# Value products of an attention stage: from 65 columns of the whole array to 64 columns in two halves

## The chip, the cores and the metric

The kernel runs on one core of one Trainium2 chip. The metric is the device time of one execution in microseconds (us), median of three runs.

## What is computed

One transformer layer on 2048 tokens, in float32: a projection of 1024 columns to 33 blocks of 128, five kinds of attention on heads of 64 columns, an output projection and a gated feed-forward part. The change lies in the attention. For each of its heads the reference does this, with another mask per kind:

```python
s = jnp.where(mask, s + bias, -jnp.inf)
m = jnp.max(s, axis=-1)
p = jnp.exp(s - m[..., None])
den = jnp.sum(p, axis=-1)
o = jnp.einsum('ngrbqk,nbkgd->nbqgrd', p, vb.astype(jnp.float32))
o = (o / den.transpose(0, 3, 4, 1, 2)[..., None]).reshape(n, L, G, R, hd)
```

## The kernel before

`attend` (from L847) works through 36 units, one per head and kind: 12 of kind b (dilated windows, three spacings called folds: 1, 4 and 16), 6 of kind k (compressed keys), 6 of kind c (a short window with a sink), and 6 pairs of w (a window of 512) and s (selected blocks, up to the whole past). A unit has 16 tiles of 128 queries, so there are 576 steps n, one tile each. The first 18 units are k and b, then come the c units, then w and s in turn. A tile attends to 1 or 2 key blocks of 128 (b, c), up to 5 (w) or up to 16 (s).

Each engine has its own loop over n, written out by hand; semaphores tie them. For a tile:

- TensorE (`scores`, L1254) multiplies queries and keys into `s_ps` in pieces of up to 512 columns, two products each (L1292, L1293). It does so some tiles ahead of the rest, as far as buffers allow.
- VectorE (`bias`, L1454) adds the bias table, writes the tile's scores to SBUF and keeps the row's extreme in `negm` (L1483, L1487).
- ScalarE (`weigh`, L1394) takes the exponential in place (L1399).
- TensorE (`turn`, L1295) transposes the weights, block by block, into `t_ps` (L1304); ScalarE and VectorE copy four blocks at a time to `turned_w` (`take`, L1371, copies on L1389).
- TensorE (`weigh_values`, L1308) multiplies, for a group g of four tiles, each key block's values by the turned weights of all the tiles that see it: 128 to 512 moving columns per product, all summed in one bank, `ot_ps` (L1329). The stationary values have 64 columns and a column of ones, 65 in all, so that row 64 of `ot_ps` is the sum of the weights. Kind k has 97 columns.
- ScalarE copies `ot_ps` to `ot` (`take_out`, L1402, L1407), TensorE turns it back in four transposes into `on_ps` (`turn_out`, L1334, L1342), and VectorE divides by the sum and scales (`finish`, L1490). In the w and s units GpSimd adds the scaled rows to those already there (`add_rows`, L1222, L1232).

A group's values are multiplied in the first three of the four steps n = 4g+5 to 4g+8 (`values_in`, L940), its result is copied by ScalarE at step 4g+8 and turned back at step 4g+9. In a step the TensorE loop (L1354 to L1368) goes through the pieces of scores that are due; after each come some transposes of the step's tile, and then a share of the values:

```python
a, z = (start + (end - start) * y // len(some) for y in (x, x + 1))
if z > a:
    weigh_values(g, a, z)
```

`value_steps` (L934) gives a group's products: a key block and the tiles that see it. All groups but those of kind k have 726 products: 216 with one tile (128 moving columns), 234 with two, 66 with three, 210 with four. Each float32 product stands in the profile as two records of the same shape.

The selection in the k units also uses `turn_choice` (L1345), four transposes on 32 columns (L1351), eight times in all.

Of the kernel before, what the change touches and what calls it, by code (L numbers as in the profile page):

```python
# [1 line left out]

# [7 lines left out]
ACT = mybir.ActivationFunctionType  # L10
ALU = mybir.AluOpType
AX = mybir.AxisListType

P = 128
# [3 lines left out]
NT = T // P  # L18
HD = 64
# [827 lines left out]
def attend(nc, idt, z_hi, z_lo, v_heads, gates, bias_b, bias_c, bias_s, bias_w, own_block, sinks, cmp_bias, pick_bias,  # L847
# [100 lines left out]
    pick_batch = {batch["pick"]: b for b, batch in enumerate(batches) if "pick" in batch}  # L948
    steps = {"b": 1, "c": 2, "w": 2, "s": 2, "k": 5}
    links = [sum(steps[kind[x // 4]] - (kind[x // 4] == "k" and units[x // 4].h % R == 0) for x in range(g))  # L950
# [12 lines left out]
    with ExitStack() as ctx:  # L963
# [3 lines left out]
        peak = sb("peak", [P, 8, 4])  # L967
        negm = sb("negm", [P, 32])
# [9 lines left out]
        shares = sb("shares", [P, 4, NS])  # L978
        add = sb("add", [P, 4, HD])
        pt = sb("pt", [P, 2, 12, HD + 2])  # L980
# [33 lines left out]
        oh_in = [sem("oh_in0"), sem("oh_in1")]  # L1014
        zeroed = sem("zeroed")
        scored = sem("scored")
        biased = sem("biased")
# [32 lines left out]
        def out_width(g):  # L1050
            return HD + 1 + (NS if kind[g // 4] == "k" else 0)

# [14 lines left out]
        def _(sp):  # L1067
# [68 lines left out]
            for u in range(NU):  # L1136
# [22 lines left out]
                for n, x in far_at.after.get(u, []):  # L1159
                    sp.dma_start(far[:], bias_s[units[x].h]).then_inc(far_in, 16)  # L1160
                sp.wait_ge(summed, 4 * u + 4)
                for n, x in kv_at.after.get(u, []):
# [19 lines left out]
        def _(pool):  # L1182
# [70 lines left out]
        def _(pe):  # L1253
# [54 lines left out]
            def weigh_values(g, a, z):  # L1308
# [3 lines left out]
                if a == 0:  # L1312
                    for e in range(2):
                        last = max([x["count"] for x in batches[:group_batch[g] + 1] if x["eng"] == e], default=0)
                        if last:
                            pe.wait_ge(taken[e], last)
                    if g:
                        pe.wait_ge(ot_taken, g)
                    if g % 4 == 0 and unit.kind != "k":
                        pe.wait_ge(v_in[s], v_count[kv_at.of_unit[u]])  # L1320
                blocks = value_steps(g)
                for x in range(a, z):
                    kb, has = blocks[x]
                    first, step = unit.place(has[0], kb), NT if unit.chosen else max(unit.back, 1)
# [46 lines left out]
        def take(eng, e, some):  # L1371
            for b in some:
# [12 lines left out]
                if g >= 2:  # L1385
                    eng.wait_ge(summed, g - 1)
                out = turned_w[:, g % 2, batch["place"]:batch["place"] + count, :]
# [5 lines left out]
        def _(act):  # L1393
            def weigh(n):  # L1394
                if len(units[n // NT].cuts(n % NT)) > 1:
                    act.wait_ge(peaked, tops[n])
                else:
                    act.wait_ge(biased, piece0[n + 1])
                act.activation(weights(n), weights(n), ACT.Exp, bias=negm[:, n % 32:n % 32 + 1], scale=-1.0)\  # L1399
                   .then_inc(weighed, 1)  # L1400

            def take_out(g):  # L1402
                act.wait_ge(summed, g + 1)
                if g:
# [37 lines left out]
        @blk.vector  # L1442
        def _(dve):
            def gates_and_sinks():
                dve.wait_ge(sink_in, 16)
# [44 lines left out]
            def finish(g):  # L1490
                u, on = g // 4, on_ps[:, :, 0:HD + 1]
                unit, n = units[u], out_at.of_unit[u]
# [8 lines left out]
                if unit.kind == "b":  # L1501
                    dve.tensor_copy(rows[:, :, HD + 1:HD + 2], negm[:, (4 * g) % 32:(4 * g) % 32 + 4].unsqueeze(2))\
                       .then_inc(chain, 1)
                    dve.wait_ge(chain, at + 1)
                    dve.tensor_copy(rows[:, :, 0:HD + 1], on).then_inc(out_done, 1)
                elif unit.kind == "k":
# [15 lines left out]
                elif unit.kind == "c":  # L1522
                    es_at = (4 * g) % 8
                    dve.wait_ge(es_done, g - 4 * kind.index("c") + 1)
                    dve.tensor_tensor(coef[:].unsqueeze(2), on[:, :, HD:HD + 1], es[:, es_at:es_at + 4].unsqueeze(2),
                                      ALU.add).then_inc(chain, 1)
                    dve.wait_ge(chain, at + 1)
                    dve.reciprocal(coef[:], coef[:]).then_inc(chain, 1)
                    dve.wait_ge(chain, at + 2)
                    dve.tensor_tensor(rows[:, :, 0:HD], on[:, :, 0:HD], coef[:].unsqueeze(2).to_broadcast([P, 4, HD]),  # L1530
                                      ALU.mult).then_inc(out_done, 1)
                else:
                    column = 3 * unit.h + (2 if unit.kind == "w" else 1)
                    dve.reciprocal(coef[:].unsqueeze(2), on[:, :, HD:HD + 1]).then_inc(chain, 1)
                    dve.wait_ge(chain, at + 1)
# [802 lines left out]
```

## Time and profile before

| | |
|---|---|
| time, median of 3 runs | 3460.95 us (3460.68 to 3462.28) |
| span of the profiled execution | 3458.5 us |
| TensorE busy | 3367.9 us (97%) |
| VectorE, ScalarE, GpSimd busy | 1387.8, 1161.9, 570.3 us (40%, 34%, 16%) |
| attention | about 806 to 1782 us of the span |
| costliest line there | L1329, the value products |

The page lists no time of its own for the profiled execution. The runs stand 2.2 to 3.8 us above its span, so its time is taken as the span and about 2.5 us around it, which is the median.

How to read it: a record's time on TensorE is modelled at its end, so the busy time of a line, a union of records, says less than the distance from one start to the next. What counts below are starts of neighbouring groups in the timeline.

### The profile page before, as it was taken

How to read it: one execution, taken by the hardware profiler on the slowest of the kernel's cores; microseconds unless marked ns; L12 is line 12 of the kernel's file. 1: busy time of each engine (PE TensorE's matmuls, PEld its weight loads, DVE VectorE, ACT ScalarE, POOL GpSimd, SP SyncE). 2: the span in 40 equal slices, each digit the busy share in tenths (PEclk: the TensorE clock that was granted, in tenths of full speed). 3: DMA queues.
4: the chain of work that ended last, by engine and by line, in shares of the span. 5: the costliest groups of instructions: out<-in, count | busy, mean ns of one | idle time of the engine just before them, and what ended most of it. 6: DMA issues, size and time to landing. Idle time of an engine off the chain costs nothing. (4 is left out here: it accounts for less than half of the span.)

```text
span 3458.5 us, 45539 instructions
## 1 busy us (share of the span) xinstructions
PE 3367.9 (97%) x16630; PEld 2713.9 (78%) x16630; DVE 1387.8 (40%) x3841; ACT 1161.9 (34%) x1979; POOL 570.3 (16%) x503
## 2 busy tenths in 40 slices
PE   8999999998998999999999999999999999999998
PEld 6888888887777866666668878888888788888887
DVE  5111101106766766666655444403440244115421
ACT  5111111115666755554543333302330233113310
POOL 1566655430000013232010000000000000000000
PEclk9999999999999999999999999999999999999999
DMA  5789975567879722332227775566556655665553
GB/s 191 271 314 325 327 253 198 207 215 180 199 187 227 170 72 74 74 87 56 70 74 215 233 277 194 204 234 235 192 194 243 232 195 195 243 233 202 192 192 141
DMA packets 299253, 676.04 MB, mean 195 GB/s; under 512 B 99392, under 2 KB 154944, under 8 KB 284864
## 3 DMA queue, kind: packets, MB, share of 16 engines
q1 hardware_dynamic: 265344, 517.80, 47.1%
q0 software_dynamic: 33696, 155.40, 12.5%
q8 instruction: 134, 2.20, 0.3%
q14 instruction: 79, 0.65, 0.1%
HBM read 495.93 MB, written 185.57 MB: 197 GB/s over the span
## 5 line engine op out<-in xcount | busy, mean ns | idle before, releaser
L1329 PE MATMUL a_ot_ps<-a_turned_w,vs 128*65 128x256 f32 (+3 forms) x1452 | 449.7, 421 | 1.1 <-issue 1.1
L542 PE MATMUL z_banks<-h_hi,z_w_hi 128*128 128x512 f32 x972 | 381.2, 392 | 0.0
L542 PE MATMUL z_banks<-h_hi,z_w_lo 128*128 128x512 f32 x972 | 378.4, 389 | 0.0
L1611 PE MATMUL banks<-low,f_own 128*128 128x512 f32 x1344 | 313.2, 392 | 11.0 <-DMA f_own<-f_lo 6.1
L1611 PEld LDWEIGHTS banks<-low,f_own 128*128 128x128 f32 x1344 | 254.8, 190 | 65.3 <-issue 12.1
L1399 ACT ACTIVATE w_small<-w_small,a_negm 128x128 f32<-128x128 f32 (+3 forms) x510 | 246.7, 518 | 158.2 <-DVE a_negm L1483 94.0
L1329 PEld LDWEIGHTS a_ot_ps<-a_turned_w,vs 128*65 128x65 f32 x1452 | 179.8, 139 | 82.8 <-issue 70.3
L1483 DVE CUSTOM_DVE_ANT_0 w_small<-a_s_ps,near 128x128 f32<-128x128 f32 (+2 forms) x456 | 169.2, 394 | 166.9 <-PE a_s_ps L1293 143.8
L1304 PE MATMUL a_t_ps<-idt,w_small 128*128 128x128 f32 x1092 | 212.8, 278 | 0.0
L542 PEld LDWEIGHTS z_banks<-h_hi,z_w_hi 128*128 128x128 f32 x972 | 182.7, 188 | 36.8
L542 PEld LDWEIGHTS z_banks<-h_hi,z_w_lo 128*128 128x128 f32 x972 | 182.6, 188 | 36.9
L322 ACT ACTIVATE st_hi<-z_banks 128x512 fp32r<-128x512 f32 (+1 forms) x100 | 59.8, 598 | 443.9 <-PE z_banks L542 319.7
L460 DVE TENSOR_TENSOR st_lo<-z_banks,st_hi 128x512 fp32r<-128x512 f32 x76 | 52.3, 692 | 384.1 <-ACT st_hi L322 307.8
L1389 ACT ACTIVATE a_turned_w<-a_t_ps 128x512 f32<-128x512 f32 (+3 forms) x255 | 138.7, 549 | 200.5 <-PE a_t_ps L1304 200.1
L2148 DVE SCALAR_TENSOR_TENSOR f_acc<-banks,vk,f_gp 128x1024 f32<-128x1024 f32 x16 | 20.5, 1284 | 450.2 <-POOL vk L1980 450.2
L542 PE MATMUL z_banks<-h_lo,z_w_hi 128*128 128x512 f32 x488 | 190.0, 389 | 0.0
L542 PE MATMUL z_banks<-low,z_w_hi 128*128 128x512 f32 x484 | 188.7, 390 | 0.0
L1292 PE MATMUL a_s_ps<-low 128*128 128x512 f32 (+3 forms) x384 | 185.4, 486 | 0.7 <-DVE a_negm L1483 0.3
L2088 ACT ACTIVATE f_u<-banks 128x512 f32<-128x512 f32 x176 | 105.1, 597 | 226.2 <-PE banks L1611 226.2
L1611 PE MATMUL banks<-low,k_hi 128*128 128x512 f32 x768 | 179.4, 389 | 0.0
L1611 PE MATMUL banks<-low,k_lo 128*128 128x512 f32 x768 | 179.3, 389 | 0.0
L2125 DVE COPY f_u<-f_halo 128x2 f32<-128x2 f32 x176 | 29.9, 170 | 357.2 <-ACT f_u L2088 343.7
(256 smaller groups left out, 6723.5 us busy)
## 6 DMA issues: line engine op xcount, KB each, us to landing
f_own<-f_hi SPq DMA_DIRECT2D x88, 512.0 KB, 3.7
f_own<-f_lo SPq DMA_DIRECT2D x88, 512.0 KB, 4.6
z_xs<-in_w_ffn POOLq DMA_DIRECT2D x33, 1024.0 KB, 8.2
f_hi<-z_v_hi POOLq DMA_DIRECT2D x33, 1024.0 KB, 5.1
f_lo<-z_xs POOLq DMA_DIRECT2D x33, 1024.0 KB, 5.9
low<-z_hi SPq DMA_DIRECT2D x48, 512.0 KB, 7.3
k_hi<-f_hi SPq DMA_DIRECT2D x44, 512.0 KB, 3.6
k_hi<-f_lo SPq DMA_DIRECT2D x44, 512.0 KB, 4.5
```

The lines of the kernel that those rows point to most:

```text
L322: act.activation(out.bitcast(F32) if is_value(j) else out, bank, ACT.Copy).then_inc(zhi_done, 1)
L460: dve.tensor_tensor(low, bank, high, ALU.subtract).then_inc(zlo_done, 1)
L542: last = pe.matmul(banks[:, 4 * k + n, :], w[:, k, c, :], h[c][:, tok], start=(c == order[0] and q == 0), stop=(c == DC - 1 and q == 2))
L1292: pe.matmul(out, query, hi[:, start + a:start + z], start=True, stop=False)
L1304: ins = pe.transpose(t_ps[:, b % TB, i, :], weights(n)[:, x * P:(x + 1) * P], idt[:])
L1329: last = pe.matmul(ot_ps[0:out_width(g), at:at + count * P], values, rows, start=(x == 0), stop=(x == len(blocks) - 1), skip_group_check=True)
L1389: ins = eng.activation(out, src, ACT.Copy) if e == 0 else eng.tensor_copy(out, src)
L1399: act.activation(weights(n), weights(n), ACT.Exp, bias=negm[:, n % 32:n % 32 + 1], scale=-1.0)\
L1483: dve.tensor_tensor_reduce(weights(n)[:, a:z], s_ps[:, c % SB, 0:z - a], table[:, at + a:at + z], -0.125, floor, ALU.add, ALU.min, low).th ...
L1611: last = pe.matmul(out, w[:, c * P:(c + 1) * P], rows[:, c, :], start=(c == 0 and x == 0), stop=(c == DC - 1 and x == 2))
L2088: act.activation(u[:, k, b, 2:QT + 2], banks[:, 2 * k + b, :], ACT.Copy).then_inc(u_done, 1)
L2125: dve.tensor_copy(u[:, k, b, 0:2], halo[:, b, j, :]).then_inc(edge_done, 1)
```

## The change

Values are multiplied on 64 columns, without the column of ones. Products of even key blocks write partitions 0 to 63 of `ot_ps` and use the first half of the array's columns; those of odd key blocks write partitions 64 to 127 and use the second half. `value_steps` lets the two kinds alternate. Where a tile sees no block of one parity, a product with a tile of zeros (`blank`) fills its columns, so that all 128 partitions hold sums. That makes 828 products: 318 with one tile, 102 of them blank, and 234, 66 and 210 with two, three and four. Group and third stay as they were, but a step's values now come in one run, after the last piece of scores and its transposes. Kind k stays on 97 columns.

The sum of the weights comes from the exponential instead, as its accumulated output, into `dens` beside `negm` in one tile. `turn_out` turns 128 partitions instead of 65, and `finish` adds the two halves: with a reduction over pairs (b, c), or by scaling both halves and having GpSimd add twice (w, s).

```diff
@@ value_steps @@
-        return [(kb, [t for t, kbs in mine if kb in kbs]) for kb in sorted({kb for _, kbs in mine for kb in kbs})]
+        every = [(kb, [t for t, kbs in mine if kb in kbs]) for kb in sorted({kb for _, kbs in mine for kb in kbs})]
+        if unit.kind == "k":
+            return [(kb, has, None) for kb, has in every]
+        halves = []
+        for half in range(2):
+            some = [(kb, has, half) for kb, has in every if kb % 2 == half]
+            bare = [t for t, kbs in mine if all(kb % 2 != half for kb in kbs)]
+            halves.append(some + [(None, [t], half) for t in bare])
+        return [step for pair in zip_longest(*halves) for step in pair if step is not None]
...
-        ot = sb("ot", [HD + 1 + NS, 512])
+        ot = sb("ot", [P, 512])
...
-            return HD + 1 + (NS if kind[g // 4] == "k" else 0)
+            return HD + 1 + NS if kind[g // 4] == "k" else 2 * HD
@@ add_rows, GpSimd @@
-                pool.tensor_tensor(rows, rows, add[:], ALU.add).then_inc(out_done, 1)
+                pool.tensor_tensor(rows, rows, add[:, :, 0:HD], ALU.add).then_inc(upper_added, 1)
+                pool.wait_ge(upper_added, g - late + 1)
+                pool.tensor_tensor(rows, rows, add[:, :, HD:2 * HD], ALU.add).then_inc(out_done, 1)
@@ weigh_values, TensorE @@
-                    values = vk[:, unit.h // R, :] if unit.kind == "k" else vs[:, s, unit.row(kb), :]
-                    last = pe.matmul(ot_ps[0:out_width(g), at:at + count * P], values, rows,
-                                     start=(x == 0), stop=(x == len(blocks) - 1), skip_group_check=True)
-                if z == len(blocks):
-                    last.then_inc(summed, 1)
+                    if half is None:
+                        values, lines = vk[:, unit.h // R, :], slice(0, out_width(g))
+                    else:
+                        values, lines = vs[:, s, unit.row(shown), 0:HD], slice(half * HD, (half + 1) * HD)
+                    if kb is None:
+                        values = blank[:]
+                    mine = [y for y, block in enumerate(blocks) if block[2] == half]
+                    ins = pe.matmul(ot_ps[lines, at:at + count * P], values, rows,
+                                    start=(x == mine[0]), stop=(x == mine[-1]), skip_group_check=True)
+                    if x == mine[-1]:
+                        ins.then_inc(summed, 1)
@@ the loop over steps, TensorE @@
-                    a, z = (start + (end - start) * y // len(some) for y in (x, x + 1))
-                    if z > a:
-                        weigh_values(g, a, z)
+                    if x == len(some) - 1 and end > start:
+                        weigh_values(g, start, end)
@@ weigh, ScalarE @@
-                act.activation(weights(n), weights(n), ACT.Exp, bias=negm[:, n % 32:n % 32 + 1], scale=-1.0)\
-                   .then_inc(weighed, 1)
+                total = dens[:, n % 32:n % 32 + 1] if kind[n // NT] != "k" else None
+                act.activation(weights(n), weights(n), ACT.Exp, bias=negm[:, n % 32:n % 32 + 1], scale=-1.0,
+                               accum_out=total).then_inc(weighed, 1)
@@ finish, VectorE: kinds b, c, then w and s @@
+                halves = on_ps[:].rearrange("p i (h d) -> p i d h", h=2)
...
-                    dve.tensor_copy(rows[:, :, 0:HD + 1], on).then_inc(out_done, 1)
+                    dve.tensor_reduce(rows[:, :, 0:HD], halves, AX.X, ALU.add).then_inc(out_done, 1)
...
-                    dve.tensor_tensor(rows[:, :, 0:HD], on[:, :, 0:HD], coef[:].unsqueeze(2).to_broadcast([P, 4, HD]),
+                    dve.tensor_tensor(rows[:, :, 0:HD], rows[:, :, 0:HD], coef[:].unsqueeze(2).to_broadcast([P, 4, HD]),
...
-                    dve.tensor_tensor(add[:], on[:, :, 0:HD], coef[:].unsqueeze(2).to_broadcast([P, 4, HD]),
+                    dve.tensor_tensor(add[:], on_ps[:], coef[:].unsqueeze(2).to_broadcast([P, 4, 2 * HD]),
                                       ALU.mult).then_inc(added, 1)
```

How this moves TensorE's instructions, at two neighbouring steps of an s unit. Before (output sizes stand as partitions x columns; `a_s_ps` are scores, `a_t_ps` transposes of weights, `a_on_ps` those of the result, `a_ot_ps` the values):

```order
L1304 MATMUL a_t_ps<-idt,a_w_big 128x128 x3
L1342 MATMUL a_on_ps<-idt,a_ot 128x65 x4
L1329 MATMUL a_ot_ps<-a_turned_w,vs 65x512
L1292 MATMUL a_s_ps<-low 128x512
L1293 MATMUL a_s_ps<-low,qm 128x512
L1304 MATMUL a_t_ps<-idt,a_w_big 128x128 x3
L1329 MATMUL a_ot_ps<-a_turned_w,vs 65x512
L1292 MATMUL a_s_ps<-low 128x512
L1293 MATMUL a_s_ps<-low,qm 128x512
L1304 MATMUL a_t_ps<-idt,a_w_big 128x128 x4
L1329 MATMUL a_ot_ps<-a_turned_w,vs 65x512
L1292 MATMUL a_s_ps<-low 128x512
```

and now:

```order
L1322 MATMUL a_t_ps<-idt,a_w_big 128x128 x3
L1368 MATMUL a_on_ps<-idt,a_ot 128x128 x4
L1310 MATMUL a_s_ps<-low 128x512
L1311 MATMUL a_s_ps<-low,qm 128x512
L1322 MATMUL a_t_ps<-idt,a_w_big 128x128 x3
L1310 MATMUL a_s_ps<-low 128x512
L1311 MATMUL a_s_ps<-low,qm 128x512
L1322 MATMUL a_t_ps<-idt,a_w_big 128x128 x4
L1355 MATMUL a_ot_ps<-a_turned_w,vs 64x512 x3
L1310 MATMUL a_s_ps<-low 128x512
```

The three value products, which stood one behind each piece of scores, now stand together at the end of the step, and the transposes of the result are 128 columns wide.

On VectorE, the end of a group of kind c, between two tiles' biases (`ISA` rows). Before:

```order
L1483 ISA a_negm 128x1
L1525 TENSOR_TENSOR a_coef<-a_on_ps,a_es 128x4
L1528 RECIPROCAL a_coef<-a_coef 128x4
L1530 TENSOR_TENSOR a_oh<-a_on_ps,a_coef 128x4x64
L1483 ISA w_small,a_negm<-a_s_ps,near,a_nsink 128x256
```

and now:

```order
L1511 ISA a_stats 128x1
L1554 TENSOR_TENSOR a_coef<-a_stats,a_es 128x4
L1556 TENSOR_REDUCE a_oh<-a_on_ps 128x4x64
L1558 RECIPROCAL a_coef<-a_coef 128x4
L1560 TENSOR_TENSOR a_oh<-a_oh,a_coef 128x4x64
L1511 ISA w_small,a_stats<-a_s_ps,near,a_nsink 128x256
```

One instruction more stands in front of the next tile's bias, the reduction that adds the halves.

## Rows read from the trace of the kernel before

**Rows 1.** The page: the span, and busy time of each engine.

```profile
span 3458.5 us, 45539 instructions
PE 3367.9 (97%) x16630; PEld 2713.9 (78%) x16630; DVE 1387.8 (40%) x3841; ACT 1161.9 (34%) x1979; POOL 570.3 (16%) x503
```

**Rows 2.** Busy time by stretch: k and b, c, w and s; then PEclk, DMA, GB/s.

```profile
806.00:1100.00 294.00, 263.10 (x1747) 219.63 (x1747) 193.72 (x981) 179.56 (x422) 5.92 (x9) 0.95 0.79 190
1100.00:1194.00 94.00, 90.46 (x694) 78.05 (x693) 73.41 (x286) 71.16 (x166) 3.34 (x4) 1.00 0.77 181
1211.00:1782.00 571.00, 563.85 (x3023) 379.56 (x3021) 362.58 (x1288) 286.31 (x420) 121.41 (x156) 1.00 0.27 69
```

**Rows 3.** TensorE's groups by shape (x records | busy us, mean ns | idle before).

```profile
L1329 PE MATMUL a_ot_ps<-a_turned_w,vs 128*65 128x512 f32 x420 | 201.7, 594 | 0.0
L1329 PE MATMUL a_ot_ps<-a_turned_w,vs 128*65 128x256 f32 x468 | 133.2, 379 | 0.4 <-issue 0.4
L1329 PE MATMUL a_ot_ps<-a_turned_w,vs 128*65 128x128 f32 x432 | 80.7, 278 | 0.7 <-issue 0.7
L1329 PE MATMUL a_ot_ps<-a_turned_w,vs 128*65 128x384 f32 x132 | 54.0, 491 | 0.0
L1342 PE MATMUL a_on_ps<-idt,a_ot 65*128 65x65 f32 x480 | 53.6, 235 | 12.4 <-ACT a_ot L1407 11.6
```

**Rows 4.** TensorE's timeline, end of the attention: start, duration, group, records.

```profile
1762.71 2.32 PE L1329 MATMUL a_ot_ps<-a_turned_w,vs 128*65 128x512 f32 x8
1765.71 0.47 PE L1342 MATMUL a_on_ps<-idt,a_ot 65*128 65x65 f32 x4 [0.68 <-ACT a_ot L1407]
1766.01 12.62 PE L1329 MATMUL a_ot_ps<-a_turned_w,vs 128*65 128x512 f32 x32
```

**Rows 5.** Waits from 1208 to 1782 us (total, times, longest).

```profile
ACT a_turned_w L1389 <- PE a_t_ps L1304: 171.7, 106, 4.3
DVE w_small L1483 <- PE a_s_ps L1293: 101.7, 89, 3.9
```

**Rows 6.** TensorE's timeline in the feed-forward part, products of type float32r.

```profile
2760.22 5.60 PE L1611 MATMUL banks<-low,k_hi 128*128 128x512 f32 x24
2765.66 5.60 PE L1611 MATMUL banks<-low,k_lo 128*128 128x512 f32 x24
```

**Rows 7.** TensorE's timeline around a `turn_choice` (L1351), in a b unit of fold 16.

```profile
1085.49 0.60 PE L1329 MATMUL a_ot_ps<-a_turned_w,vs 128*65 128x128 f32 x4
1085.93 0.60 PE L1351 MATMUL a_t_ps<-idt,a_turned_w 128*32 128x128 f32 x4
1086.28 0.31 PE L1292 MATMUL a_s_ps<-low 128*128 128x128 f32 x1
1086.42 0.27 PE L1293 MATMUL a_s_ps<-low 128*128 128x128 f32 x1
```

**Rows 8.** The weight loads of the same stretch.

```profile
1085.42 0.42 PEld L1329 LDWEIGHTS a_ot_ps<-a_turned_w,vs 128*65 128x65 f32 x4
1085.82 0.42 PEld L1351 LDWEIGHTS a_t_ps<-idt,a_turned_w 128*32 128x32 f32 x4
```

**Rows 9.** ScalarE's timeline: an activation with accumulated output in the feed-forward part.

```profile
2345.68 1.02 ACT L2104 ACTIVATE near<-banks 128x1024 bf16<-128x1024 f32 x1 [99.03 <-PE banks L2036]
2346.61 0.20 ACT L2104 ACTIVATION_READ_ACCUMULATOR near<-banks 128x1 f32 x1
```

**Rows 10.** VectorE's groups by shape from 800 to 1790 us.

```profile
L1389 DVE COPY a_turned_w<-a_t_ps 128x512 f32<-128x512 f32 x182 | 125.1, 689 | 16.3 <-PE a_t_ps L1304 15.6
L1483 DVE CUSTOM_DVE_ANT_0 a_w_big<-a_s_ps,a_far 128x512 f32<-128x512 f32 x156 | 104.2, 687 | 43.2 <-PE a_s_ps L1293 42.9
L1540 DVE TENSOR_TENSOR a_add<-a_on_ps,a_coef 128x256 f32<-128x256 f32 x48 | 20.4, 425 | 1.9 <-DVE a_coef L1536 0.3
```

**Rows 11.** GpSimd's additions in the same stretch.

```profile
L1232 POOL TENSOR_TENSOR a_oh<-a_oh,a_add 128x256 f32<-128x256 f32 x48 | 32.8, 683 | 527.0 <-DVE a_add L1540 489.7 <-issue 37.4
```

**Rows 12.** Waits from 806 to 1100 us (total, times, longest).

```profile
PE a_s_ps L1292 <- DVE a_negm L1483: 21.2, 22, 7.3
```

More of the change, by code:

```diff
@@ L1 @@
 from contextlib import ExitStack
+from itertools import zip_longest
 import concourse.bass as bass
@@ L948, in attend @@
     pick_batch = {batch["pick"]: b for b, batch in enumerate(batches) if "pick" in batch}
-    steps = {"b": 1, "c": 2, "w": 2, "s": 2, "k": 5}
+    steps = {"b": 1, "c": 3, "w": 2, "s": 2, "k": 5}
+    sums = [0]
+    for g in range(N // 4):
+        sums.append(sums[-1] + len({half for _, _, half in value_steps(g)}))
     links = [sum(steps[kind[x // 4]] - (kind[x // 4] == "k" and units[x // 4].h % R == 0) for x in range(g))
@@ L967, in attend @@
         peak = sb("peak", [P, 8, 4])
-        negm = sb("negm", [P, 32])
+        stats = sb("stats", [P, 32, 2])
+        dens, negm = stats[:, :, 0], stats[:, :, 1]
+        blank = sb("blank", [P, HD])
         turned_w = sb("turned_w", [P, 2, 4 * NT, P])
-        ot = sb("ot", [HD + 1 + NS, 512])
+        ot = sb("ot", [P, 512])
         oh = sb("oh", [P, 2, NT, HD + 2])
@@ L978, in attend @@
         shares = sb("shares", [P, 4, NS])
-        add = sb("add", [P, 4, HD])
+        add = sb("add", [P, 4, 2 * HD])
         pt = sb("pt", [P, 2, 12, HD + 2])
@@ L1015, in attend @@
         zeroed = sem("zeroed")
+        blank_set = sem("blank_set")
+        upper_added = sem("upper_added")
         scored = sem("scored")
@@ L1160, in _ @@
                     sp.dma_start(far[:], bias_s[units[x].h]).then_inc(far_in, 16)
-                sp.wait_ge(summed, 4 * u + 4)
+                sp.wait_ge(summed, sums[4 * u + 4])
                 for n, x in kv_at.after.get(u, []):
@@ L1320, in weigh_values @@
                         pe.wait_ge(v_in[s], v_count[kv_at.of_unit[u]])
+                        pe.wait_ge(blank_set, 1)
                 blocks = value_steps(g)
                 for x in range(a, z):
-                    kb, has = blocks[x]
-                    first, step = unit.place(has[0], kb), NT if unit.chosen else max(unit.back, 1)
+                    kb, has, half = blocks[x]
+                    shown = unit.tiles[has[0]][0] if kb is None else kb
+                    first, step = unit.place(has[0], shown), NT if unit.chosen else max(unit.back, 1)
                     count = len(has)
@@ L1385, in take @@
                 if g >= 2:
-                    eng.wait_ge(summed, g - 1)
+                    eng.wait_ge(summed, sums[g - 1])
                 out = turned_w[:, g % 2, batch["place"]:batch["place"] + count, :]
@@ L1443, in _ @@
         def _(dve):
+            dve.memset(blank[:], 0.0).then_inc(blank_set, 1)
             def gates_and_sinks():
@@ L1490, in finish @@
             def finish(g):
-                u, on = g // 4, on_ps[:, :, 0:HD + 1]
+                u, on, at32 = g // 4, on_ps[:, :, 0:HD + 1], (4 * g) % 32
+                halves = on_ps[:].rearrange("p i (h d) -> p i d h", h=2)
+                den = stats[:, at32:at32 + 4, 0:1]
                 unit, n = units[u], out_at.of_unit[u]
@@ L1501, in finish @@
                 if unit.kind == "b":
-                    dve.tensor_copy(rows[:, :, HD + 1:HD + 2], negm[:, (4 * g) % 32:(4 * g) % 32 + 4].unsqueeze(2))\
-                       .then_inc(chain, 1)
+                    dve.tensor_copy(rows[:, :, HD:HD + 2], stats[:, at32:at32 + 4, :]).then_inc(chain, 1)
                     dve.wait_ge(chain, at + 1)
-                    dve.tensor_copy(rows[:, :, 0:HD + 1], on).then_inc(out_done, 1)
+                    dve.tensor_reduce(rows[:, :, 0:HD], halves, AX.X, ALU.add).then_inc(out_done, 1)
                 elif unit.kind == "k":
@@ L1524, in finish @@
                     dve.wait_ge(es_done, g - 4 * kind.index("c") + 1)
-                    dve.tensor_tensor(coef[:].unsqueeze(2), on[:, :, HD:HD + 1], es[:, es_at:es_at + 4].unsqueeze(2),
+                    dve.tensor_tensor(coef[:].unsqueeze(2), den, es[:, es_at:es_at + 4].unsqueeze(2),
                                       ALU.add).then_inc(chain, 1)
-                    dve.wait_ge(chain, at + 1)
+                    dve.tensor_reduce(rows[:, :, 0:HD], halves, AX.X, ALU.add).then_inc(chain, 1)
+                    dve.wait_ge(chain, at + 2)
                     dve.reciprocal(coef[:], coef[:]).then_inc(chain, 1)
-                    dve.wait_ge(chain, at + 2)
-                    dve.tensor_tensor(rows[:, :, 0:HD], on[:, :, 0:HD], coef[:].unsqueeze(2).to_broadcast([P, 4, HD]),
+                    dve.wait_ge(chain, at + 3)
+                    dve.tensor_tensor(rows[:, :, 0:HD], rows[:, :, 0:HD], coef[:].unsqueeze(2).to_broadcast([P, 4, HD]),
                                       ALU.mult).then_inc(out_done, 1)
@@ L1533, in finish @@
                     column = 3 * unit.h + (2 if unit.kind == "w" else 1)
-                    dve.reciprocal(coef[:].unsqueeze(2), on[:, :, HD:HD + 1]).then_inc(chain, 1)
+                    dve.reciprocal(coef[:].unsqueeze(2), den).then_inc(chain, 1)
                     dve.wait_ge(chain, at + 1)
```

2 lines of the change are left out of this document (1 added, 1 removed).

## The prediction

> **What bounds the kernel now.** I read the page first: TensorE is busy for 97% of the span and no other engine for more than 40% [rows 1]. The change lies in the attention, so I read the busy time by stretch next [rows 2]. In the w and s stretch TensorE is busy for 564 of 571 us at the full granted clock (1.00, the level of 2.4 GHz), VectorE for 363 and ScalarE for 286. In the c stretch it is 90 of 94, with VectorE at 73 and ScalarE at 71. In the k and b stretch it is 263 of 294, and TensorE waits there for VectorE to empty score buffers [rows 12]. Waits of the w and s stretch run the other way: ScalarE and VectorE wait for TensorE, 172 and 102 us at the head of the list [rows 5]. So w and s last as long as TensorE's work, c nearly so, and k and b only in part.
>
> Busy time is a union of modelled records, so I price TensorE by starts. The shapes and counts of the value records are in [rows 3]. At the end of the attention 32 of them run alone [rows 4]: 13 products with 512 moving columns, one each with 384, 256 and 128, two records each, in 12.62 us. 0.429 us for a record with 512 columns and 0.3225, 0.2155 and 0.1085 for the others, close to their share of the columns, make 12.45; the rest is the tail of the last record. The moving columns alone set the pace. A transpose on 32 stationary columns takes the same 0.11 us for 128 moving columns as a value record on 65 [rows 7]. Fewer stationary columns therefore save nothing by themselves; the change pays only if records in the two halves run at the same time.
>
> **The change part by part.**
>
> *Value products.* Before: 432, 468, 132 and 420 records [rows 3] at the four prices are 370.5 us, of which w has 90.3, s 175.2, b 64.8, c 40.1. After, 828 products have 636, 468, 132 and 420 records: 392.6 us if one stands behind the other. That is the lower end of the gain: a loss of 22.1. For the other end, take products in order, each with its two records in its own half. A product's second record must follow its first, but the next product's first record can run beside it. A run then lasts one record of the first product, the longer of each two neighbours, and one record of the last. The 16 products at the very end take 12.45 us in records before and 6.65 after. Summed over all 360 runs this gives 280.1 us: b 64.0, c 33.7, w 67.7, s 114.6, so 0.8, 6.4 and, in w and s together, 83.2 us less.
>
> No row of before shows two records side by side in two halves. I take the overlap, for two reasons. The input path is used by half: products of type float32r move 512 columns in 0.227 us (24 records from 2760.22 to 2765.66, [rows 6]), value records need 0.429, so two value streams carry no more than one stream that was seen. And the array already holds several records: each lasts 278 ns on average at 128 columns [rows 3], while a new one starts every 109 ns. The Trainium skill (TensorEngine Tiling (Array Packing), Key Properties) says that tiles work independently and load weights and multiply in parallel. By that rule the value products cost the 280.1 us; without it, the 392.6.
>
> *Turning the result back.* Four transposes with 65 columns hold TensorE for 0.30 us, start to next start [rows 4]. With 128 columns each needs 0.11 [rows 7], four 0.44. That is 0.14 us for 120 groups: 17 us, 7 in b, 3 in c, 7 in w and s.
>
> *Changes between whole array and halves.* There are 358 runs with one before and one after, 716. `turn_choice` makes such a change, to 32 columns and back. Its records start 0.44 us after four value records did, 0.11 each, and the weight loads run beside the records before [rows 7, 8]. So I price a change at nothing.
>
> *Sums from the exponential.* 480 exponentials gain a read of the accumulator. In the one shown the read starts 0.09 us before the activation's end and ends 0.11 after it [rows 9]; so 0.11 to 0.20 us of ScalarE each, and I take 0.11, since neighbours overlap: 21 us in b, 11 in c, 21 in w and s. This also delays the weights of each tile by as much, which the tiles scored ahead cover.
>
> *Adding the halves.* VectorE reads 512 results in place of 256 or 260: 0.69 us, as for a copy of 512, in place of 0.43 as for 256 [rows 10]. That is 0.26 us in 48 groups of b and 48 of w and s, 12 us each. In c the reduction comes on top of the scaling: 0.69 in 24 groups, 17 us. GpSimd's second addition costs 48 times 0.68 us; it was idle for 527 us before the first one [rows 11], and what waits for it is the next group, four steps later. Only behind the last group do these lie bare, about 1 us, which is in the 8 us below. The tile of zeros is set once, beside the first loads.
>
> *One run per step.* Between the pieces of a step's scores TensorE loses the values it did while VectorE emptied `s_ps`. In s a piece of 512 costs TensorE about 0.45 (two records as in [rows 6]) and its four transposes 0.44. VectorE needs 0.69 for the bias of a piece and 0.69 for every second copy of four blocks, some 1.0 [rows 10]. So it falls behind by up to 0.15 us per piece, 0 to 36 us over the 240 pieces of s, and catches up in the runs of values, which come in three steps of four. I put 8 us on this in w and s.
>
> *The sum.* In w and s: -83 + 7 + 8 = -68; there VectorE comes to 375 and ScalarE to 307 of some 500 us, so TensorE still bounds. In k and b: -1 + 7, and 1 for the later weights: +7. In c TensorE would save 3, but ScalarE comes to 82 and VectorE to 90 of 94 us [rows 2], with TensorE at 87. I take a loss of 3. Together -58. The profiled execution has a span of 3458.5 and about 2.5 us around it, which is the median of the runs; so **3403 us**. The likeliest case has a range of its own. If records overlap better than by my rule (a short record lets the next start before its neighbour ends) the products come to about 265, and with no wait added the sum is -105 + 17 = -88: 3373. If each of the 276 changes of half in w and s costs the 0.07 us from a weight load's start to its product's start (1085.42 to 1085.49, [rows 7, 8]) that is 19 us, and if the wait on VectorE comes to its 36 us in place of 8, 28 more: 3450.
>
> **The rivals.**
>
> *The halves do not run together.* One record occupies the array whatever its columns. For it: no row shows otherwise, and all records of [rows 4, 7] start one by one. Against it: the two reasons above. Then the value products cost 22 us more, the transposes 17, the later weights and c 3: **3503 us**, slower. The point at which it decides: with a share f of the overlap the sum is 54 - 112 f, so below about a half the change loses. It is also what comes out if the change doesn't do what it says, with both parities on the same columns; the output partitions in the diff speak against that.
>
> *Each change of mode empties the array.* Bounded by a record's lasting time less its spacing, 0.17 us [rows 3], the 716 changes cost up to 122 us: **3525 us**. Above 0.08 us each, the gain is gone. [Rows 7] speak against it, with eight changes to 32 columns but none to 64. The same section of the Trainium skill says that changing the tiling mode drains TensorE. By it, 3525; by the rows, nothing.
>
> *The gain goes into waits.* Records overlap, but VectorE and ScalarE, or weight loads for the halves, hold TensorE up for another 50 us or so in w and s: **3453 us**, near no change. Against it: VectorE's 375 us of some 500.
>
> **How the numbers follow.** I give the forecast 0.68, the halves one by one 0.22, the emptied array 0.05, the waits 0.05. The likeliest case alone reaches from 3373 to 3450; that holds about 0.63. To leave out no more than 2 in 10 the range must take in the slower rival, so it is 3372 to 3508. A measurement of this kernel tells about 0.2%, 7 us, from no change. Faster: the forecast, and a little of the emptied array at a small price, 0.70. The same: most of the waits, 0.05. Slower: the halves one by one and the rest, 0.25.
>
> **What the profile of the changed kernel would show.** Value records of 64 columns with starts closer than 0.429 us for 512 columns, and the last 32 of them in about 6.8 us instead of 12.6, if they overlap; in about 12.6 if not. Transposes of the result 0.11 us apart. The first record after a run of values with no gap that was not there before, if a change of mode is free. A read of the accumulator behind 480 exponentials. The w and s stretch at about 500 us instead of 571, with TensorE still above nine tenths; c not shorter; k and b longer by some 7 us. The forecast is wrong if the value records start one by one, or if TensorE's idle time in w and s grows by more than 20 us.

## The result and the profile after

The changed kernel takes 3443.4 us (3441.3 to 3444.1, 4 runs) and the kernel before, in the same runs, 3461.2 us: a ratio of 0.9945 [0.9931, 0.9959]. That is faster by 17.8 us or 0.5%, clear of the noise, where the forecast was 58 us. The profiled execution has a span of 3441.9 us and takes 3443.7.

The page, for [rows 1]:

```profile
span 3441.9 us, 46500 instructions
...
PE 3361.9 (98%) x16834; PEld 2647.1 (77%) x16834; DVE 1429.1 (42%) x3866; ACT 1209.3 (35%) x2459; POOL 602.4 (18%) x551
```

Busy time by stretch, for [rows 2], with the same columns (k and b, c, w and s):

```profile
806.00:1117.00 311.00, 288.46 (x1869) 205.22 (x1868) 206.21 (x972) 195.60 (x603) 5.91 (x9) 0.97 0.74 180
1117.00:1224.00 107.00, 104.49 (x731) 69.81 (x730) 85.83 (x306) 78.89 (x261) 3.33 (x4) 1.00 0.66 157
1224.00:1770.00 546.00, 535.86 (x3187) 349.90 (x3186) 392.04 (x1355) 326.11 (x647) 156.39 (x206) 0.99 0.32 82
```

TensorE is the bound in all three, as before. By the exponentials (each unit from its first one, the last unit to its last one), k and b went from 288 to 309 us, c from 94 to 107, w and s from 563 to 516. Behind the last exponential stand the last values, where 7 us more were gained. So w and s gained some 54 of the 68 us expected, and the other stages lost 33 us.

TensorE's timeline at the end of the attention, for [rows 4]. Busy time of the value products' forms (x records | busy us, mean ns | idle), for [rows 3], stands under it:

```profile
1751.37 0.66 PE L1368 MATMUL a_on_ps<-idt,a_ot 128*128 128x128 f32 x4 [0.73 <-ACT a_ot L1433]
1751.96 6.66 PE L1355 MATMUL a_ot_ps<-a_turned_w,vs 128*64 128x512 f32 x32
```

```profile
L1355 PE MATMUL a_ot_ps<-a_turned_w,vs 128*64 128x512 f32 x420 | 120.3, 610 | 0.0
...
L1355 PE MATMUL a_ot_ps<-a_turned_w,vs 128*64 128x256 f32 x468 | 114.7, 403 | 0.0
L1355 PE MATMUL a_ot_ps<-a_turned_w,vs 128*64 128x128 f32 x432 | 82.5, 295 | 0.0
...
L1368 PE MATMUL a_on_ps<-idt,a_ot 128*128 128x128 f32 x480 | 73.7, 276 | 10.2 <-ACT a_ot L1433 9.7
```

The 32 last records take 6.66 us, not 12.62: the halves run together. Most of their records start in pairs, 5 to 7 ns apart.

Now one run of values and what stands around it. Before, weight loads and records of TensorE in s (the loads are PEld):

```profile
1337.32 0.41 PE L1342 MATMUL a_on_ps<-idt,a_ot 65*128 65x65 f32 x4
1337.51 0.20 PEld L1329 LDWEIGHTS a_ot_ps<-a_turned_w,vs 128*65 128x65 f32 x2
1337.57 1.02 PE L1329 MATMUL a_ot_ps<-a_turned_w,vs 128*65 128x512 f32 x2
1338.01 0.19 PEld L1292 LDWEIGHTS a_s_ps<-low 128*128 128x128 f32 x1 [0.29 <-issue]
```

After, the same two engines around a run of six records:

```profile
1461.91 0.60 PE L1322 MATMUL a_t_ps<-idt,a_w_big 128*128 128x128 f32 x4
...
1462.44 0.20 PEld L1355 LDWEIGHTS a_ot_ps<-a_turned_w,vs 128*64 128x64 f32 x4 [0.17 <-ACT a_turned_w L1414]
1462.44 1.93 PE L1355 MATMUL a_ot_ps<-a_turned_w,vs 128*64 128x512 f32 x6
...
1464.30 0.19 PEld L1310 LDWEIGHTS a_s_ps<-low 128*128 128x128 f32 x1 [0.81 <-issue]
1464.30 0.50 PE L1310 MATMUL a_s_ps<-low 128*128 128x512 f32 x1
...
1464.64 0.39 PE L1311 MATMUL a_s_ps<-low,qm 96*128 96x512 f32 x1
```

Before, the values' weights were loaded (1337.51) while the records ahead still ran, and the next scores' weights (1338.01) while the values did. After, the loads stand still for 0.17 us ahead of the run and 0.81 us behind its last load; each load starts together with its own record. The view puts the 0.17 us here down to ScalarE's copy, but in all 358 runs the first load starts 1 or 2 ns ahead of its record, where before it started 31 to 226 ns ahead.

Starts of records give the price. In: 203 ns from the last transpose on 128 columns to the first value record (the median of 352 runs), 109 before. A half's second record of 512 columns follows the first after 480 ns in place of 429; with 256 and 128 columns it is 51 ns more too. Out: the last 512-column record started at 1463.781 (single records of the trace), the scores follow 522 ns later and their second record 334 ns after that, 856 in all; in the run shown of before, 27 and 637, 664 in all. That is 93 + 51 + 192 ns, 0.34 us, for this run. Over all runs, with the same shapes compared, the way out costs 150 ns more where transposes follow and 193 to 202 where scores do, 0.18 on average: 0.33 us a run, or 358 x 0.33 = about 118 us. (The expectations below were written with 45 ns for the first record, and 0.32.)

The profile counts no idle time of TensorE ahead of these records (0.0 in the lines above), so its busy share rose while this was lost. A price of this kind had stood in the prediction only for a rival. So the theories put to the test were:

- **Theory A**: changes of mode empty the array and stop the loading ahead, some 0.32 us per run; the overlap is better than expected, and the two nearly cancel.
- **Theory B**: the loss is the sums on ScalarE and the additions on VectorE.
- **Theory C**: the loss is the bunching of values into one run per step.

### The profile page after: what moved, and what is told of

Same layout as the page of the kernel before. It is cut to its first block and busy times, and to the rows that moved or that the text cites. A ratio compares the mean times of both kernels' runs of the same rounds, so it can differ in the third digit from the quotient of the medians.

```text
span 3441.9 us, 46500 instructions
## 1 busy us (share of the span) xinstructions
PE 3361.9 (98%) x16834; PEld 2647.1 (77%) x16834; DVE 1429.1 (42%) x3866; ACT 1209.3 (35%) x2459; POOL 602.4 (18%) x551
## 5 line engine op out<-in xcount | busy, mean ns | idle before, releaser
L1425 ACT ACTIVATE w_small<-w_small,a_stats 128x128 f32<-128x128 f32 (+3 forms) x510 | 257.8, 517 | 142.3 <-DVE a_stats L1511 90.3
L1355 PE MATMUL a_ot_ps<-a_turned_w,vs 128*64 128x256 f32 (+3 forms) x1452 | 288.6, 439 | 0.0
L2134 ACT ACTIVATE near<-banks 128x1024 bf16<-128x1024 f32 x16 | 16.4, 1024 | 448.4 <-PE banks L2066 448.4
L1322 PEld LDWEIGHTS a_t_ps<-idt,w_small 128*128 128x128 f32 x1092 | 134.7, 141 | 50.7 <-issue 26.7
```

The costliest lines, as they stand in the source:

```text
L1322: ins = pe.transpose(t_ps[:, b % TB, i, :], weights(n)[:, x * P:(x + 1) * P], idt[:])
L1355: ins = pe.matmul(ot_ps[lines, at:at + count * P], values, rows, start=(x == mine[0]), stop=(x == mine[-1]), skip_group_check=True)
```

## Experiments

**One run per group of four tiles.**

```diff
-        if third == 3 or not 0 <= g < N // 4:
+        if third != 0 or not 0 <= g < N // 4:
             return g, 0, 0
-        count = len(value_steps(g))
-        return g, -(-count * third // 3), -(-count * (third + 1) // 3)
+        return g, 0, len(value_steps(g))
```

> The changed kernel, with all value products of a group of four query tiles in one run, at the first of its three steps: 120 runs on halves of the array instead of 358, so 238 fewer changes into halves and back; products, sums and additions stay. Theory A (every run pays about 0.32 us for its change into halves and out of them, the traces' gaps: 202 ns for 109 on the way in, 45 ns at the first pair, 199 ns or 151 ns on the way out): 238 x 0.32 = 76 us less than 3443.4, so about 3367 us (3355 to 3385). Theory B (the loss in b and c is the exponential's sums on ScalarE and the additions on VectorE): 3443, within 7 us. Theory C (the loss is that value products come in a bunch, for which the scores, and with them VectorE, wait): bunches three times as long, so slower than 3443, 3450 to 3480.

Measured: 3425.5 us, 0.9891 [0.9874, 0.9907] of the kernel before. Only 18 us less than the changed kernel. A's number missed and B's and C's too. TensorE's waits over the attention, of the kernel before, the changed kernel and this one (us, times, longest):

```profile
PE a_s_ps L1292 <- DVE a_negm L1483: 21.5, 23, 7.3
PE a_on_ps L1342 <- ACT a_ot L1407: 13.2, 26, 1.9
```

```profile
PE a_s_ps L1310 <- DVE a_stats L1511: 14.7, 17, 7.2
PE a_on_ps L1368 <- ACT a_ot L1433: 11.8, 23, 1.9
```

```profile
PE a_on_ps L1367 <- ACT a_ot L1432: 55.8, 81, 2.2
PE a_s_ps L1309 <- DVE a_stats L1510: 24.4, 24, 8.4
```

The turning-back now waits 55.8 us for ScalarE's copy of the result. My reading was that three steps in four have no values in them, so that TensorE runs through them faster than ScalarE and the copy comes late; the run a step later tests it. From start to start, the pairs that enter or leave a run take 133 us less, with 16 more between values, which now stand inside a run more often. The other pairs took 98 back, 54 of them ahead of the turning-back (85.0 us, 31.1 in the changed kernel).

**Values between the score pieces, as the kernel before had them.**

```diff
-                    if x == len(some) - 1 and end > start:
-                        weigh_values(g, start, end)
+                    a, z = (start + (end - start) * y // len(some) for y in (x, x + 1))
+                    if z > a:
+                        weigh_values(g, a, z)
```

> The changed kernel, with the value products spread between the score pieces of a step as the kernel before has them: 503 runs instead of 358, 145 more changes into halves and back. Theory A: 145 x 0.32 = 46 us more than 3443.4, about 3490 us (3475 to 3500). Theory B: 3443, within 7 us. Theory C: no bunches any more, so the loss of c and b comes back, 3410 to 3443 us.

Measured: 3537.1 us, 1.0219 [1.0202, 1.0236]. All three ranges missed. The direction is A's, twice the size: 94 us for 145 more runs. C's has the wrong sign. More than half of it is not the way in and out: the time inside the runs (first start to the end of the last record by its columns) rose from 256 to 312 us. Some 7 us of that are first records; the rest I put down to cuts that part products which had run as a pair. The other 38 us are 0.26 per run, near the 0.28 of the way in and out alone.

**All products in one half.** Both parities use columns 0 to 63; nothing is blank and nothing added.

```diff
-        halves = []
...
-        return [step for pair in zip_longest(*halves) for step in pair if step is not None]
+        return [(kb, has, 0) for kb, has in every]
...
```

> The changed kernel with every value product in the first half of the array, odd key blocks too: the same 358 runs and changes into halves, but no product beside another, no blank products and nothing to add. Theory A: the value products take what they took before (392 us in a row, by the program's columns), and the changes come on top: 3461 + 358 x 0.32 = about 3576 us (3550 to 3590); the difference to the changed kernel, about 133 us, is then what the overlap of the halves saves. Theory B: without the additions and with free changes of mode it is the kernel before with the exponential's sums: 3461 to 3495 us. Theory C: as B, 3461 to 3495.

Measured: 3570.2 us, 1.0315 [1.0296, 1.0335], as A said. TensorE's timeline at the end of the attention:

```profile
1878.49 0.46 PE L1361 MATMUL a_on_ps<-idt,a_ot 64*128 64x64 f32 x4 [0.68 <-ACT a_ot L1426]
1878.87 12.67 PE L1348 MATMUL a_ot_ps<-a_turned_w,vs 128*64 128x512 f32 x32
```

12.67 us for the same 32 records, 12.62 in the kernel before: in one half they queue. This kernel has the changes of mode without the overlap. (A's 392 us hold the blank products, which are not there; without them it is 370.)

**The exponential's sums alone**, on the kernel before.

```diff
-        negm = sb("negm", [P, 32])
+        stats = sb("stats", [P, 32, 2])
+        dens, negm = stats[:, :, 0], stats[:, :, 1]
...
-                act.activation(weights(n), weights(n), ACT.Exp, bias=negm[:, n % 32:n % 32 + 1], scale=-1.0)\
-                   .then_inc(weighed, 1)
+                total = dens[:, n % 32:n % 32 + 1] if kind[n // NT] != "k" else None
+                act.activation(weights(n), weights(n), ACT.Exp, bias=negm[:, n % 32:n % 32 + 1], scale=-1.0,
+                               accum_out=total).then_inc(weighed, 1)
```

> The kernel before with the exponential writing the sums of the weights too, for every kind but k; nobody reads them, and the values keep their 65 columns and the whole array. It is the price of 480 extra reads of ScalarE's accumulator alone. Theory A: within 5 us of the kernel before (3456 to 3466), since TensorE sets the time there. Theory B: a good part of the 33 us by which b, c and k got longer, so 3475 to 3495 us. Theory C: 3456 to 3466.

Measured: 3469.2 us, 1.0025 [1.0015, 1.0035], 8.5 us more than before: 3 us above A's range and 6 below B's. TensorE's wait for the copy of the result grows from 13.2 to 19.3 us; here are its waits in this kernel and in the one with all products in one half:

```profile
PE a_s_ps L1293 <- DVE a_stats L1485: 23.5, 27, 7.1
PE a_on_ps L1343 <- ACT a_ot L1409: 19.3, 36, 2.0
```

```profile
PE a_s_ps L1303 <- DVE a_stats L1504: 16.5, 17, 8.2
PE a_on_ps L1361 <- ACT a_ot L1426: 8.1, 18, 0.8
```

From these four: 3570.2 - 3469.2 = 101 us is what 358 changes in and out cost without overlap, 0.28 us each (0.27 to 0.30 over the four runs of the one half). That is net: the two waits shown are 18 us shorter in the one half, and with them the changes come to 119 us, 0.33 each, which is the price by starts. In the profiled runs TensorE stood at 1.2 GHz for 38 us of the attention in the one half and 24 in the other, which can hold up to 7 us of this. The two kernels also differ in the order, one run per step in place of shares between the pieces, which was not tried by itself on the whole array. 3570.2 - 3443.4 = 127 us is what the overlap gives back, less blank products, wider turning-back and additions.

**One run per group, a step later.** If the first experiment lost its gain at ScalarE's copy, moving that wait should bring it out. Against the one-run kernel:

```diff
-        if third != 0 or not 0 <= g < N // 4:
+        if third != 1 or not 0 <= g < N // 4:
...
-                    if x == 0 and n >= 9 and (n - 9) % 4 == 0:
-                        turn_out((n - 9) // 4)
+                    if x == 0 and n >= 10 and (n - 10) % 4 == 0:
+                        turn_out((n - 10) // 4)
...
-                if n >= 9 and (n - 9) % 4 == 0:
-                    finish((n - 9) // 4)
+                if n >= 10 and (n - 10) % 4 == 0:
+                    finish((n - 10) // 4)
...
```

> As the run with one run of value products per group (3425.5 us), but the run is one step later, and turning the result back, its finish on VectorE and the addition on GpSimd are one step later too. In the one-run kernel TensorE stood 85.0 us before its 143 first transposes of the turning-back (594 ns each, 259 ns in the kernel before), because the copy of the result on ScalarE was late; 238 changes of mode less had shortened the rest by some 100 us. Theory A (changes of mode are what the change loses, and the one-run kernel only lost its gain again at this wait): the wait falls back to some 0.12 us each, 85 - 17 = 68 us less, about 3360 us (3345 to 3395). Theory C (one bunch of products for four steps starves VectorE and ScalarE, whatever waits for them): the wait comes back before the scores or the transposes, 3405 to 3430 us.

Measured: 3394.0 us, 0.9799 [0.9783, 0.9815]: 31 us less than with the run a step earlier and 49 less than the changed kernel. TensorE's waits:

```profile
PE a_s_ps L1309 <- DVE a_stats L1510: 26.0, 27, 7.3
PE a_t_ps L1321 <- ACT a_turned_w L1413: 8.0, 12, 1.7
PE a_s_ps L1309 <- issue: 7.9, 1, 7.9
PE a_on_ps L1367 <- ACT a_ot L1432: 7.8, 16, 0.7
```

The wait for the copy fell from 55.8 to 7.8 us, as A said; but part came back before transposes and scores, as C said. Both are at work: the time lies within A's range, at its upper end, 34 us above its likeliest.

**Two runs per group, a step later.** Against the kernel just shown:

```diff
-        if third != 1 or not 0 <= g < N // 4:
+        if third not in (1, 2) or not 0 <= g < N // 4:
             return g, 0, 0
-        return g, 0, len(value_steps(g))
+        count = len(value_steps(g))
+        return g, count * (third - 1) // 2, count * third // 2
```

> As the one-run kernel with the later step, but two runs per group of tiles, one in each of two steps: 239 runs in place of 358 or 120. Theory A: 119 changes less than the changed kernel, 119 x 0.32 = 38 us, and the wait before the turning-back (31.1 us there) falls by some 15 us: 3443 - 53 = about 3390 us (3375 to 3405), between the changed kernel and the one-run kernel with the later step. Theory C: bunches half as long wait less, so it is faster than one run with the later step.

Measured: 3399.1 us, 0.9815 [0.9799, 0.9832]. Within A's range and 5 us above one run, not below as C wanted. The 119 more runs cost 38 us at A's price; that only 5 show suggests that the shorter bunches give most of it back, which was not tried apart.

**The same order without halves**: the kernel before with the edits of the last but one, and with the values behind a step's last piece of scores, as in the changed kernel.

> The kernel before (whole array, 65 columns, no sums by the exponential) with the same order of work as the one-run kernel with the later step: one run of value products per group, turning-back, finish and addition one step later. It has no change of mode to save. Theory A: the order alone is worth what the kernel before waits ahead of the turning-back, 36.7 us over 142 transposes, less 0.11 us each: some 21 us at most, so 3440 to 3462 us. Theory C: the bunches cost here too, 3462 to 3500 us. If the order alone gave 3400 us or less, neither theory would hold, and the later step and not the modes would be what is gained.

Measured: 3484.6 us, 1.0063 [1.0046, 1.008]. The order is worth nothing by itself. Where there is no change of mode to save, one bunch per group costs 21 us, which is C's range. At this order the halves with all that comes with them are worth 3484.6 - 3394.0 = 91 us.

**The choice as a product.** The prediction had called a change of mode free because of [rows 7, 8].

```diff
-                    last = pe.transpose(t_ps[0:NS, b % TB, i, :], unsel[:, 4 * q + i, :], idt[:])
+                    last = pe.matmul(t_ps[0:NS, b % TB, i, :], unsel[:, 4 * q + i, :], idt[:], start=True, stop=True)
```

> The kernel before, in which the 32 small transposes of the choice (32 columns of the array, 8 groups of four) are plain products with the identity instead: the same tiles, a product and not a transpose. Theory A, with the transposes on 32 columns running as whole-array work and the product not: a gap of about 0.2 us or more appears where there was none, from the last value record to the first of the four (176 ns now) and after the last to the scores (33 ns now), some 0.1 us and 0.3 us longer. If a change of mode costs only what the kind of product costs: the records keep their distance (within 60 ns) and only the products themselves are longer. Either way the time stays within 5 us of the kernel before.

Measured: 3465.0 us (one run), within 5 us. The timeline at the place of [rows 7, 8]:

```profile
1085.21 0.60 PE L1329 MATMUL a_ot_ps<-a_turned_w,vs 128*65 128x128 f32 x4
...
1085.74 0.79 PEld L1351 LDWEIGHTS a_t_ps<-idt,a_turned_w 128*32 128x32 f32 x8 [0.17 <-issue]
1085.74 1.06 PE L1351 MATMUL a_t_ps<-idt,a_turned_w 128*32 128x128 f32 x8
1086.73 0.19 PEld L1292 LDWEIGHTS a_s_ps<-k_hi,low 128*128 128x128 f32 x1 [0.20 <-issue]
1086.73 0.33 PE L1292 MATMUL a_s_ps<-k_hi,low 128*128 128x128 f32 x1
```

The same 32 columns, and now the loads stand still for 0.17 us on the way in and 0.20 on the way out. From start to start it is 202 or 203 ns in place of 109 or 110 ahead of the first record, where values of 128 columns end, and 202 or 203 in place of 28 or 29 behind the last. (Of the eight places, one of before ran at 1.2 GHz, with 213 and 70.) So the eight groups of transposes in the kernel before made no change of mode, whatever the tile column of the trace says. The Trainium skill (TensorEngine Tiling (Array Packing), Restrictions) says that column tiling disables the transpose mode for float32 input; these two traces agree.

**Half after half.** How far does TensorE reach for a product in the other half?

```diff
-        return [step for pair in zip_longest(*halves) for step in pair if step is not None]
+        return halves[0] + halves[1]
```

> The one-run kernel with the later step (3394 us), with a group's value products listed half by half: all of the first half, then all of the second, and not one of each in turn. If TensorE starts products in the order of the program and lets only neighbours overlap (the rule by which the prediction costed the value products), nothing but the last of one half and the first of the other can overlap, and some 110 to 130 us come back: about 3510 us. If each half has a queue of its own that runs far ahead, they still overlap: 3394 us, within 8.

Measured: 3467.5 us, 1.0015 [1.0005, 1.0024], 73 us above its comparison and between the two. By the exponentials 70 us of it are in w and s, whose runs are long. The last 32 records:

```profile
1774.06 11.43 PE L1354 MATMUL a_ot_ps<-a_turned_w,vs 128*64 128x512 f32 x32
```

Their starts: twelve records come one by one, then

```
1779.264  13th of 16 of the first half   512 columns
1779.269  1st of the second half         512
1779.693  14th of the first              512
1779.749  2nd of the second              512
1780.122  15th of the first              256
1780.179  3rd of the second              512
1780.338  16th of the first              256
1780.608  4th of the second              512
```

The second half starts when three records of the first are still to come. It is three in every one of the 120 runs, by their shapes. So the reach is three records: neither neighbours alone nor a queue without end.

**A version from the parts that gained.** Halves in c, w and s with one run per group; b as in the kernel before but in two runs; the later step for all. The diff is that of the later step, and

```diff
-        if unit.kind == "k":
+        if unit.kind in "kb":
             return [(kb, has, None) for kb, has in every]
...
+        if kind[g // 4] in "cws":
+            return g, 0, count * (2 - third)
+        return g, count * (third - 1) // 2, count * third // 2
...
```

> A version put together from the traces so far: halves only where they gained (c, w and s, one run of value products per group, 72 changes into halves in all); b keeps the whole array, 65 columns and no sums by the exponential, in two runs per group; turning-back, finish and addition one step later for all. Theory A, by the stages measured: s 278, c 89 and w 220 us as in the one-run kernel with the later step, b 197 us as in the kernel before, k 91 us as in the two-run kernel, in place of 278, 89, 220, 200 and 96 there: 8 us less than 3394, about 3386 us (3376 to 3394). If b's halves gain what the overlap saves in the other stages, it is slower than 3394.

Measured: 3384.1 us, 0.9773 [0.9759, 0.9786]: 78 us faster than the kernel before, 59 than the changed one, and within A's range. In b a tile sees one or two blocks: at the prices of the prediction the longer halves of its runs come to 52 us in place of 65, or 0.27 us for each of its 48 groups, no more than a change in and out costs. The two edits to b, the whole array and two runs, were not tried apart.

> The same, with two runs per group in w. Theory A: 24 more changes of mode, 24 x 0.32 = 8 us more, if nothing is gained by it: 3394 us; the starving of VectorE by one long bunch (theory C) gives back 2 us of w by the two-run kernel: 3384 us.

With two runs per group in w it takes 3383.9 us, 0.9775 [0.9759, 0.979]: the same. C's number (3384) is met, and w's bunches and its changes of mode weigh alike.

## Why the prediction was right or wrong

The sign and the range held; the size did not, since two terms were wrong by some 100 and 50 us in opposite directions. That the sign held is luck: with the first error alone the same sum gives 3403 + 101 = 3504 us, slower than before.

- *Changes between whole array and halves* is **the step that failed**. "So I price a change at nothing" rested on [rows 7, 8], and those transposes change no mode. It cost 101 us, 0.28 us for a way in and out; with the waits that went, 0.33, or 0.16 for each of 716 changes. That fits the rival that empties the array, whose bound was 0.17 us each; it got 0.05 and should have been a term of the sum. The time that it gave, 3525 us, came out too long mainly because the next term was priced 50 us too dear. The rule of the Trainium skill quoted with that rival, that a change of tiling mode drains TensorE, agrees with these runs, and the rows that were set against it did not bear on it.
- *Value products*: the overlap was right, the rule for it too cautious. It priced 280 us; a pair of neighbours starts within 7 ns, and a product does not wait for the second record of the one ahead, so a run lasts as long as its longer half. At the prediction's own prices the longer halves add up to 238 us. The time inside runs is 256 us with the slow first records, and 238 without them (358 x 51 ns = 18 us). Between values, start to start, the one-half kernel spends 330.1 us and the changed kernel 190.5: 140 us by overlap, where the rule gave 90 (370.5 less 280.1).
- *Turning the result back*: priced 17 us. From transpose to transpose of it the trace went from 32.7 to 47.5 us: 15.
- *Sums from the exponential*: priced as later weights, 1 us, and some of c's 3. Alone they cost 8.5 us, by a wait that the sum didn't look at: ScalarE's copy of the result comes later. Nothing of it shows in the changed kernel: there this wait is 11.8 us, no longer than the 13.2 of before.
- *Adding the halves*: not tried by itself. The other terms leave it nothing: -140 + 118 + 15 and some 8 less of TensorE's two waits (34.7 us before, 26.5 after) make -15, and -17.8 was measured.
- *One run per step*: priced 8 us, 0 to 36. TensorE's wait for score buffers was 21.5 us in all of the attention before and 14.7 after, so no loss shows there; the bunches begin to cost when they are longer, 21 us with one run per group.
- What was said would be seen: 6.66 us for the last 32 records (6.8 said), k and b longer by 21 us (7 said), c by 12 (3 said), w and s at 516 us up to the last exponential (some 500 said). The gap behind a run, named as the sign of a change that isn't free, was there. Neither of the two signs by which the forecast was to be wrong came: the records overlap, and TensorE's idle time in the w and s stretch was 10 us, and 7 before.
- The rival of halves one by one has two sums that differ: 3503 us is 42 more than before, while 54 - 112 f gives 54 without overlap. Nothing else rests on the difference.

## What to carry to other kernels

A kernel that puts some products on part of the array pays when it enters and leaves that mode, here 0.28 to 0.33 us for the pair. Gather such products into few long runs, list the halves in turn so that partners are neighbours, and use it only where a run saves more than the pair costs: c, w and s here, not b. When TensorE gets faster at one step, look at what the steps without that work now wait for; here a copy that was one step too late held back 31 us.

Evidence that something is free must come from an instruction of the same sort. A transpose on 32 columns looked like a product on 32 columns in the trace and was none.

## What was not expected of the hardware

- Products in two column halves start 5 to 7 ns apart and run at full pace each (423 ns and 6 ns in turn for 512 columns). The second half can start ahead of three records of the first that stand before it in the program, and of no more, in all 120 runs of the kernel with half after half.
- Around a change of mode the weight loads, which otherwise run beside the records ahead, stand still (0.17 us in, 0.20 out with 128-column records, 0.81 behind the last load with 512). The first record behind it takes 51 ns more.
- A transpose on 32 stationary columns makes no such change; a product of the same shape does, 93 ns more ahead of it and 175 behind it.
